# Expert output stores split into halves, and expert weights requested in another order, in a two-layer decoder step with mixture of experts

**Trace summary.** How to read it: one execution, slowest core, us unless ns; L and a number is a source line. 1 busy time by engine, 2 the same in 40 slices (tenths; PEclk the granted TensorE clock), 3 DMA queues, 4 the chain that set the end, 5 groups by cost and what they waited for, 6 DMA issues and landing times.

```text
span 1829.3 us, 14683 instructions
## 1 busy us (share of the span) xinstructions
PE 1320.9 (72%) x5744; PEld 609.6 (33%) x5744; DVE 333.2 (18%) x1056; ACT 201.1 (11%) x457; POOL 94.5 (5%) x132
## 2 busy tenths in 40 slices
PE   5998998797666677667662998697746776677580
PEld 3674544332222222222221774332312222222230
DVE  0017435310000110010004224411001001110004
ACT  1113321010000100000011001011000000000010
POOL 1000211000000000000002000100000000000002
PEclk9985599698878888788885998698877888888885
DMA  9542238699867887788746333499985877887742
GB/s 224 200 163 61 67 116 329 248 401 421 332 270 297 351 349 303 298 351 330 309 189 209 152 138 154 183 380 421 383 327 226 341 323 301 356 349 299 314 190 90
DMA packets 101882, 491.27 MB, mean 269 GB/s; under 512 B 12623, under 2 KB 21999, under 8 KB 85428
## 3 DMA queue, kind: packets, MB, share of 16 engines
q1 hardware_dynamic: 80772, 452.70, 61.9%
q10 hardware_dynamic: 13840, 25.12, 4.5%
q0 software_dynamic: 7200, 12.49, 2.2%
HBM read 476.93 MB, written 25.40 MB: 275 GB/s over the span
## 4 chain that ended last, share of the span: by engine, by line
ACTq 49%; PE 31%; DMA 6%; DVE 4%; ACT 4%; issue 4%; POOL 1%; POOLq 0%; SPq 0%; DVEq 0%
ACTq L708 48%; PE bank L1532 5%; PE bank L1416 5%; PE bank L1189 4%; ACT mem L572 3%; DMA mem<-w_exp_up 3%; PE bank L1267 3%; PE bank L1431 3%; PE bank L1151 3%; DMA slot_out<-mem 1%; PE bank L1187 1%; PE bank L1242 1%; PE bank L1224 1%; PE bank L1419 1%; ACTq L624 1%
## 5 line engine op out<-in xcount | busy, mean ns | idle before, releaser
L1419 PE MATMUL bank<-mem 128*64 128x512 f32 x1024 | 549.7, 699 | 16.8 <-DMA mem<-w_exp_up 16.8
L1416 PE MATMUL bank<-mem 128*64 128x512 f32 x1024 | 550.8, 699 | 5.3 <-ACT mem L572 3.0
L1151 PE MATMUL bank<-mem 128*128 128x128 f32 (+4 forms) x798 | 133.4, 310 | 413.0 <-DVE mem L1075 318.9
L1151 PEld LDWEIGHTS bank<-mem 128*128 128x128 f32 (+4 forms) x798 | 98.4, 182 | 516.4 <-issue 413.9
L1416 PEld LDWEIGHTS bank<-mem 128*64 128x64 f32 x1024 | 157.5, 161 | 318.4 <-issue 307.8
L1431 PE MATMUL bank<-mem 128*64 128x512 f32 x1024 | 236.9, 605 | 2.1 <-DVE mem L1080 2.1
L1075 DVE TENSOR_TENSOR mem<-mem,bank 64x512 f32<-64x512 f32 x64 | 44.2, 691 | 1007.9 <-ACT mem L575 1007.9
L1419 PEld LDWEIGHTS bank<-mem 128*64 128x64 f32 x1024 | 158.0, 161 | 44.0 <-issue 22.7
L572 ACT COPY mem<-bank 128x512 f32<-128x512 f32 (+8 forms) x275 | 124.9, 492 | 426.0 <-PE bank L1151 162.4
L575 ACT ACTIVATE mem<-bank 64x512 f32<-64x512 f32 x64 | 37.6, 588 | 1056.7 <-issue 913.6
L1431 PEld LDWEIGHTS bank<-mem 128*64 128x64 f32 x1024 | 69.1, 138 | 122.1 <-issue 115.7
(11 more groups left out here) (170 smaller groups left out, 609.4 us busy)
## 6 DMA issues: line engine op xcount, KB each, us to landing
mem<-w_exp_gate SPq DMA_DIRECT2D x64, 2048.0 KB, 17.4
mem<-w_exp_up SPq DMA_DIRECT2D x64, 2048.0 KB, 22.5
mem<-w_exp_down SPq DMA_DIRECT2D x64, 2048.0 KB, 13.2
slot_out<-mem ACTq DMA_DIRECT2D x64, 256.0 KB
mem<-w_conv_in SPq DMA_DIRECT2D x6, 2048.0 KB, 15.6
mem<-w_attn_in SPq DMA_DIRECT2D x5, 2048.0 KB, 24.4
mem<-w_attn_out SPq DMA_DIRECT2D x1, 4096.0 KB, 14.2
mem<-cache_k_a SPq DMA_DIRECT2D x16, 256.0 KB, 2.6
```

What stands on the lines that cost most here:

```text
L1151: return nc.tensor.transpose(out, in_, ID[0:n, 0:n] if n is not None else ID[CAP:2 * CAP, CAP:2 * CAP])
L1416: mm(out[0:CAP, :], x[:, c, :], wg[:, c, :], start=c == 0, stop=c == DC - 1)
L1419: last = mm(out[CAP:2 * CAP, :], x[:, c, :], wu[:, c, :], start=c == 0, stop=c == DC - 1)
```

**Starting point.**

| What | Value |
|---|---|
| Median of 3 runs | 1829.36 us (1828.82 to 1835.73) |
| Profiled execution, its own time | 1830.99 us |
| Span of the profiled execution | 1829.3 us |
| TensorE busy | 1320.9 us, 72% of the span |
| ACT busy | 201.1 us, 11% |
| DVE busy | 333.2 us, 18% |
| Mean granted TensorE clock | 0.83 of full speed |
| Moved by DMA | 491.27 MB, mean 269 GB/s |
| Expert stage of layer 0 | about 340 to 969 us of the span |
| Expert stage of layer 1 | about 1178 to 1795 us of the span |

**Task.**

```
def block_ffn(args):
    xb, e = args
    hdn = jax.nn.silu(xb @ w_gate[e]) * (xb @ w_up[e])
    return hdn @ w_down[e]
...
yr = lax.map(block_ffn, (xr, block_expert)).reshape(-1, d)
return jnp.zeros_like(x2).at[tok_rows].add(yr * g_rows[:, None])
```

**Modification.** There are two edits.

1. The output of an expert was stored by one transfer whose outermost dimension was the half (2 x 64 rows x 512 numbers). It is now stored by two transfers of 64 rows x 512 numbers, one for each half. Each adds 16 to the semaphore, so every wait on a store's count has 32 where it had 16.
2. `load_expert` is cut into `load_gate_up` and `load_down`, and from expert 3 on gate and up of e+1 are asked for ahead of down of e. Each keeps the wait that it had.

```
     def store_count(layer, e):
-        return 16 * (layer * (NE // NYO) + e // NYO + 1)
+        return 32 * (layer * (NE // NYO) + e // NYO + 1)
...
-        def load_expert(layer, i, u, free=None):
-
-            e, k = number(i, u), slot_of(layer, u)
-            if free is not None:
-                wait(sp, gu_psum, free)
+        def load_gate_up(layer, e):
+            i, u = e // 6, e % 6
+            k = slot_of(layer, u)
+            if e >= 3:
+                sp.wait_ge(gu_psum, NE * layer + e - 2)
             sp.dma_start(WG[k], t["w_exp_gate"][layer, e]...).then_inc(ld_wg[k], 16)
             sp.dma_start(WU[k], t["w_exp_up"][layer, e]...).then_inc(ld_wu[k], 16)
-            if free is not None:
-                wait(sp, dn_psum, free)
+
+        def load_down(layer, e):
+            i, u = e // 6, e % 6
+            k = slot_of(layer, u)
+            if e >= 3:
+                sp.wait_ge(dn_psum, NE * layer + e - 2)
             sp.dma_start(WD[k], t["w_exp_down"][layer, e]...).then_inc(ld_wd[k], 16)
+
+        def load_expert(layer, e):
+            load_gate_up(layer, e)
+            load_down(layer, e)
 
         def experts(layer):
             base = NE * layer
-            load_expert(layer, 0, 2)
+            load_expert(layer, 2)
             sp.wait_ge(ln_done, 6 * layer + 3)
             load_ln(2 * layer + 1)
+            load_gate_up(layer, 3)
             for e in range(3, NE):
-                load_expert(layer, e // 6, e % 6, base + e - 2)
+                if e + 1 < NE:
+                    load_gate_up(layer, e + 1)
+                load_down(layer, e)
...
             def store(row0, table, y, done):
 
-                return act.dma_start(table[bass.ds(row0, CAP)].rearrange("j (h n) -> h j n", h=2),
-                                     y).then_inc(done, 16)
+                for h in range(2):
+                    act.dma_start(table[bass.ds(row0, CAP), 512 * h:512 * h + 512], y[CAP * h:CAP * h + CAP]).then_inc(done, 16)
...
-                wait(act, st_y[b], store_count(layer, e) - 16)
+                wait(act, st_y[b], store_count(layer, e) - 32)
```

More of the change, by code:

```diff
@@ L401, in experts @@
                 sp.wait_ge(s["dn"], n_more)
-                sp.wait_ge(s["st"], 16 * n_more)
+                sp.wait_ge(s["st"], 32 * n_more)
             with sp.Else():
@@ L407, in _ @@
         sp.wait_ge(smp_O, 4)
-        load_expert(0, 0, 0)
+        load_expert(0, 0)
         sp.wait_ge(smp_y, 2)
-        load_expert(0, 0, 1)
+        load_expert(0, 1)
         sp.wait_ge(op_psum, 3)
@@ L432, in _ @@
         sp.wait_ge(cv_psum, 12)
-        load_expert(1, 0, 0)
+        load_expert(1, 0)
         sp.wait_ge(cv_psum, 24)
-        load_expert(1, 0, 1)
+        load_expert(1, 1)
         sp.wait_ge(cv_lsb, 1)
@@ L534, in experts @@
                             bounds_check=NTOK - 1, oob_is_err=False).then_inc(s["gath"], 16)
-                pool.wait_ge(s["st"], 16 * n_more)
+                pool.wait_ge(s["st"], 32 * n_more)
             with pool.Else():
@@ L539, in experts @@
             for k in range(NYO):
-                pool.wait_ge(st_y[k], 16 * (NE // NYO) * (layer + 1))
+                pool.wait_ge(st_y[k], 32 * (NE // NYO) * (layer + 1))
             for j in range(6):
@@ L748, in experts @@
             for k in range(NYO):
-                act.wait_ge(st_y[k], 16 * (NE // NYO) * (layer + 1))
+                act.wait_ge(st_y[k], 32 * (NE // NYO) * (layer + 1))
             with act.If(full > 0):
@@ L758, in experts @@
                         act.wait_ge(s["dn"], n + 1)
-                        act.wait_ge(s["st"], 16 * n)
+                        act.wait_ge(s["st"], 32 * n)
                         copy(YO[0:2 * CAP, 0, :], bank[6][0:2 * CAP, :]).then_inc(s["y"], 1)
@@ L762, in experts @@
                         store(n * CAP, ymore_d[layer], YO[0:2 * CAP, 0, :], s["st"])
-                act.wait_ge(s["st"], 16 * n_more)
+                act.wait_ge(s["st"], 32 * n_more)
             with act.Else():
@@ L1097, in experts @@
                         V_.tensor_copy(HT[:, 0, :, :], bank[4][:, 0:FC * CAP].rearrange("p (f n) -> p f n", f=FC)).then_inc(s["hTe"], 1)
-                dve.wait_ge(s["st"], 16 * n_more)
+                dve.wait_ge(s["st"], 32 * n_more)
             with dve.Else():
@@ L1507, in experts @@
                         down(HT[:, 0, :, :], WD[0], bank[6]).then_inc(s["dn"], 1)
-                pe.wait_ge(s["st"], 16 * n_more)
+                pe.wait_ge(s["st"], 32 * n_more)
             with pe.Else():
```

**Predicted.** Two DMA engines carrying the store beside their weights were taken as the bound, and the weight stream as the next. Gains of 133.1 us in layer 0 and 123.8 in layer 1 took 1830.99 to 1574.1 us, range 1538 to 1625.

**After the run.** New time over old: 0.8546, so faster.

| | Before | After |
|---|---|---|
| Median of 3 runs | 1829.36 us (1828.82 to 1835.73) | 1565.06 us (1562.34 to 1567.51) |
| Profiled execution | 1830.99 us | 1565.06 us |
| Span | 1829.3 us | 1563.4 us |
| Mean granted TensorE clock | 0.83 | 0.887 |
| TensorE busy | 1320.9 us | 1312.0 us |

The ratio is 0.8546, with a 95% interval of 0.8509 to 0.8582. 1574 us was forecast, with a range of 1538 to 1625. TensorE's busy time hardly moved; what went is its idle time.

What follows compares the result with a forecast made beforehand.

Steps and rivals of the forecast that it cites:

- What bounds before: Expert stages: two DMA engines carry the store beside their weights, 0.524 MB at 26 GB/s, 20.2 us of 21.07 an expert.
- The handover at 1.0 us for both halves: ACT's queue: issuing both half stores takes 1.0 us an expert, between 2 x 0.5 and 2 x 17.8 us.
- The next bound at 16.0 us an expert: Expert stages after the change: the weight stream is the bound, 6.63 MB an expert at 415 GB/s; chance 0.78.
- the first rival: Stream runs at another rate: 1538 us at 432 GB/s, 1609 at 400, 1644 at 386; a slower stream has chance 0.08.
- The sum: Last store of layer 0 lands at 835.7 instead of 968.8, gain 133.1 us; layer 1 gains 123.8 us.
- the hole: Head of a stage: the stream stands 4.5 us because gate and up of expert 4 must wait for gate_up(1).
- the tail: End of a stage after up(31) lands: gate_up(31) 8.3, down(30) 3.5, product and transposes 1.2, down(31) 3.7, copy 0.6 us.
- The order on SP: Weight requests: the new order shortens the tail by 5 us, its hole is 4.5 against 3.2; net 3.7 us a layer.
- Done alone, the new order is worth nothing: New order of weight requests with the old store: no gain, as it takes no byte from the two full engines.
- TensorE's clock as a rival: All 16 gate_up pairs at 0.85 us make TensorE the bound, 18.9 us an expert, 1738 us; chance 0.07 in part or whole.
- The store still holds ACT: ACT's wait depends on traffic, not on the store's shape: 21 us an expert stay, 1829 us; chance 0.04.
- each half waits as the whole did: Each half's handover on ACT takes 17.8 us, so ACT needs 37.8 us an expert, 2700 us; chance 0.03.

Runs made afterwards that it cites:

- The kernels with 2, 4 and 8 outermost: Changed kernel with both stores given an outermost dimension of 2, 4 or 8 (rows interleaved): 1843.9, 1689.2 and 1604.4 us.
- the old head: Changed kernel, but down of expert 3 is asked for ahead of gate and up of expert 4: 1558.33 us, and 1555.36 us when run again.
- fewer bytes: Changed kernel with a quarter, or half, of each down matrix left out of the loads from expert 3 on: 1493.99 and 1423.70 us.

**Why the prediction was right.**

**What bounds before: right in the mechanism.** Two engines were read out of a share of 0.13, and their load of 20.2 us an expert out of it. The kernels with 2, 4 and 8 outermost bear out both, the load to about nine tenths. That the new store runs on all 16 engines, which was taken from faster stores, came true as well: a share of 1.01.

**The handover at 1.0 us for both halves: right,** 1.1 us measured. The upper end, 2 x 17.8, never came near.

**The next bound at 16.0 us an expert: right,** 15.73 measured. The whole difference is the rate, 421 GB/s instead of 415. It is a matter of which stretches were read. The two of the earlier trace rows that gave 415 take in 8 us at 393 and at 386 GB/s, at 460 and at 1220, though their shares are 1.02. The trace of the kernel before has full stretches without them, with the same store on its two engines:

```profile
390.00:437.00 47.00, 41.75 (x196) 14.91 (x192) 7.07 (x22) 5.33 (x11) 1.86 (x2) 0.93 1.01 421
...
1228.00:1275.00 47.00, 40.99 (x184) 14.40 (x180) 7.08 (x22) 4.59 (x8) 1.98 (x2) 0.89 1.02 424
```

So 421 could have been read before the run. The lower rates of the first rival did not occur in the changed kernel. Nor did a limit of 358 GB/s: 421 GB/s held for 410 us on end.

**The sum.** From the first request for expert 3 to the end of the last copy 478.0 us were worked out for each layer. To the last store's issue it took 472.4 to 474.5 us in the six stages of three profiles. The rate gives 6.6 us of it back, the hole 1 us (2.7 in layer 1 of two of the profiles), and the tail took some 3 us more than worked out. That step failed by a little: the sum lets the stream end at once and counts its last 10.1 us back to the landing of up(31). In the trace the engines end one after another. The end of layer 1, and the landing of up(31) in the chain (start, us), at 1475.20 + 31.69 = 1506.9:

```profile
1475.20 31.69 DMA mem<-w_exp_up
...
1508.00:1512.00 4.00, 4.00 (x14) 1.25 (x12) 0.00 (x0) 0.00 (x0) 0.00 (x0) 0.61 0.90 363
1512.00:1514.00 2.00, 2.00 (x12) 0.72 (x10) 0.00 (x0) 0.00 (x0) 0.00 (x0) 1.00 0.69 279
1514.00:1516.00 2.00, 2.00 (x13) 0.59 (x10) 0.00 (x0) 0.25 (x1) 0.00 (x0) 1.00 0.42 172
1516.00:1518.00 2.00, 2.00 (x12) 0.69 (x9) 0.69 (x1) 0.34 (x1) 0.00 (x0) 1.00 0.11 45
```

Added up, these shares put the mean end of the 16 engines at 1514.0, and the last engine ends after 1516. Counted back 10.1 us from the mean, up(31) would have landed at 1503.9. It landed 3.0 us later. That fits a transfer that has landed only when its slowest engine has its part, but it was not tested.

**The order on SP: the net right, its parts off.** 3.7 us a layer were worked out. Between the split alone and the changed kernel the stages differ by 5.0 and 3.7 us (478.7 and 476.1 against 473.7 and 472.4). The medians don't resolve this, 1568.41 and 1568.34, since the time ahead of the first request scatters by more. With the old head and the new order behind it the stages took 469.8 and 470.0 us. So the new head costs 4.0 and 2.4 us, where 1.3 were worked out, and the new order behind it brings 8.9 and 6.1 us, where 5 were. Part of what it brings is that the old order's own hole goes. That hole was set at 3.2 us, from 379.8 on. In the split alone these rows of layer 0 and layer 1 show it:

```profile
378.00:382.00 4.00, 4.00 (x22) 1.56 (x24) 0.42 (x1) 0.59 (x1) 0.00 (x0) 1.00 0.91 311
...
1076.00:1080.00 4.00, 4.00 (x24) 1.41 (x22) 0.42 (x1) 0.59 (x1) 0.33 (x1) 1.00 0.90 352
1080.00:1084.00 4.00, 4.00 (x22) 1.41 (x20) 0.00 (x0) 0.00 (x0) 0.00 (x0) 1.00 0.95 347
```

Set against 421 GB/s that is 1.0 and 1.4 us lost. Down(4) is asked for 26.8 us after the first request there, and 28.4 in the kernel before, from which the 3.2 was taken. That is most of the difference. The rest of the 8.9 and 6.1 us was not taken apart.

**"Done alone, the new order is worth nothing": wrong in a small way.** It costs 0.55%, and why is open.

**TensorE's clock as a rival: it went the other way.** The granted clock rose from 0.83 to 0.93 in the stage, and to 0.99 with fewer bytes.

**The store still holds ACT, and each half waits as the whole did:** neither happened. The rule of the Trainium skill ("DMA: Bandwidth & Descriptors", Rules for kernel authors) that speaks against two transfers to disjoint halves of the partitions holds for the split as such: two transfers on two engines each took 1843.9 us, as slow as one. It was the dimension ahead of the rows that cost the time: the split alone, which takes it away, is 14.2% below the kernel before.

**What to carry to other kernels.**

Look at the outermost dimension of every transfer, on both sides: a store written as "half, row, column" may run on two of sixteen engines, and the profile shows it as a DMA share of 0.13 where it moves alone, as an issuing queue that stands for many microseconds, and as a stage whose middle stays at a share of 0.79. An issuing engine that stands in a handover is a symptom. Ask which DMA engines have the most bytes, and divide these bytes by one engine's rate. And before a request is moved ahead of another, look at the first round of a loop by itself: what the new one waits for may hold up the old one while the stream has nothing else to do.

**What was not expected of the hardware.**

- The one core in use kept its stream at 421 GB/s for 410 us on end. The kernel before reached 421 and 424 GB/s too, but only for 47 us at a time.
- A handover to ACT's queue costs 0.5 us when each of 16 engines gets 4 rows, 0.53 us (never above 0.60) when each of four engines gets 16 rows, 7.7 us at the median with 32 rows for each of two engines, and 15 to 18 us with 64 rows for each of two, all beside the weight stream.
- From POOL's queue the same store took 0.83 us to hand over and went out on two engines at a time, not always the same two, in packets of some 500 bytes. The whole stream ran 3% slower beside it.
- After 460 us of a shared stream the 16 engines didn't end together: the share fell over 8 us, from 0.90 through 0.69 and 0.42 to 0.11.
